# Later filter spectra and taps in the Hyena mixer, a gate in four parts, and weight splits behind the router's input

**Profiler page.** The page is one execution under the profiler, slowest core; times in us unless marked ns, Lnnn a source line. Parts: engine busy times, 40 slices in busy tenths (PEclk is TensorE's granted clock), DMA queues, the critical chain, the costliest instruction groups (busy, mean ns, idle before and its releaser), DMA issues.

```text
span 1704.7 us, 29236 instructions
## 1 busy us (share of the span) xinstructions
PE 1630.5 (96%) x12167; PEld 1510.5 (89%) x12167; DVE 1137.3 (67%) x1558; ACT 762.9 (45%) x888; POOL 11.5 (1%) x25
## 2 busy tenths in 40 slices
PE   6999999999999889999999999999999999999997
PEld 3899778899998677899998999988989999999996
DVE  6956794777788567655467265766456556888886
ACT  2422363455334231566334246444333433666664
POOL 0000000000000000000001000000000000000000
PEclk9899999999999999999999799999989999999999
DMA  8444342366776321255565344323433454788882
GB/s 339 163 161 166 131 149 103 129 240 251 269 273 216 113 99 50 99 179 190 196 225 199 141 174 148 142 106 122 149 106 122 174 193 144 301 300 303 298 305 111
DMA packets 43512, 310.23 MB, mean 182 GB/s; under 512 B 5239, under 2 KB 5624, under 8 KB 6984
## 3 DMA queue, kind: packets, MB, share of 16 engines
q1 hardware_dynamic: 41760, 301.75, 48.3%
q0 software_dynamic: 1248, 5.72, 1.0%
q10 hardware_dynamic: 392, 1.12, 0.2%
HBM read 307.53 MB, written 1.05 MB: 181 GB/s over the span
## 4 chain that ended last, share of the span: by engine, by line
PE 81%; DVE 11%; ACT 4%; issue 2%; DMA 1%; ACTq 0%; SPq 0%; DVEq 0%
PE ps L632 15%; PE ps L634 14%; PE ps L633 14%; PE ps L638 4%; PE ps L640 4%; PE ps L639 4%; DVE wlo L1948 2%; DVE macc L1961 2%; ACT whi L1462 2%; PE ps L879 1%; PE ps L719 1%; PE ps L1327 1%; PE ps L720 1%; PE ps L721 1%; PE ps L697 1%
## 5 line engine op out<-in xcount | busy, mean ns | idle before, releaser
L1948 DVE TENSOR_TENSOR wlo<-raw,whi 128x2048 fp32r<-128x2048 f32 x218 | 497.8, 2288 | 266.6 <-ACT whi L1462 265.9
L1462 ACT ACTIVATE whi<-raw 128x2048 fp32r<-128x2048 f32 x218 | 415.8, 1910 | 202.8 <-PE ps L634 153.2
L632 PE MATMUL ps<-uhi,whi 128*128 128x256 f32 x1488 | 431.8, 290 | 3.0 <-DVE wlo L1948 2.4
L633 PE MATMUL ps<-uhi,wlo 128*128 128x256 f32 x1488 | 425.9, 286 | 0.0
L634 PE MATMUL ps<-ulo,whi 128*128 128x256 f32 x1488 | 425.5, 286 | 0.0
L632 PEld LDWEIGHTS ps<-uhi,whi 128*128 128x128 f32 x1488 | 290.4, 195 | 10.0 <-issue 6.7
L633 PEld LDWEIGHTS ps<-uhi,wlo 128*128 128x128 f32 x1488 | 290.5, 195 | 1.0 <-issue 1.0
L634 PEld LDWEIGHTS ps<-ulo,whi 128*128 128x128 f32 x1488 | 290.3, 195 | 0.0
L632 PE MATMUL ps<-hid_hi,whi 128*128 128x256 f32 x512 | 146.2, 285 | 1.6 <-ACTq L1648 1.6
L634 PE MATMUL ps<-hid_lo,whi 128*128 128x256 f32 x512 | 144.8, 283 | 0.0
L633 PE MATMUL ps<-hid_hi,wlo 128*128 128x256 f32 x512 | 144.8, 283 | 0.0
(11 more groups left out here) (474 smaller groups left out, 3043.3 us busy)
## 6 DMA issues: line engine op xcount, KB each, us to landing
raw<-weights_in SPq DMA_DIRECT2D x258, 1024.0 KB, 4.8
y<-weights_in SPq DMA_DIRECT2D x18, 1024.0 KB, 5.4
mstart<-mod_start_in SPq DMA_DIRECT2D x4, 2048.0 KB, 20.5
w1c<-cmp_w_in POOLq DMA_DIRECT2D x1, 2048.0 KB, 12.6
h<-x_in SPq DMA_DIRECT2D x1, 1024.0 KB, 8.7
ctx<-ctx_in SPq DMA_DIRECT2D x1, 1024.0 KB, 19.6
y<-decay_in ACTq DMA_DIRECT2D x1, 1024.0 KB, 4.7
out<-y SPq DMA_DIRECT2D x4, 256.0 KB, 2.1
```

Source lines behind the costliest of these rows:

```text
L632: mm(o, w0, x0, start=first, stop=False, **kw)
L633: mm(o, w1, x0, start=False, stop=False, **kw)
L1462: fn(whi[:, sl, :], raw_at(i) if n is None else raw[:, sl, :], ACT.Copy).then_inc(s("hi_ready"), 1)
L1948: tt(wlo[:, sl, :], raw_at(i) if n is None else raw[:, sl, :], f32(whi[:, sl, :]), ALU.subtract).then_inc(s("lo_ready"), 1)
```

**Timings so far.**

| What | Value |
|---|---|
| Median of three runs | 1702.21 us (1701.27 to 1705.74) |
| The profiled execution | 1706.5 us, its span 1704.7 us |
| TensorE busy | 1630.5 us, 96% of the span |
| VectorE busy | 1137.3 us, 67% |
| ScalarE busy | 762.9 us, 45% |
| Chain that ended last | TensorE 81%, VectorE 11%, ScalarE 4% |
| One split of a chunk | ScalarE 1910 ns, VectorE 2288 ns |
| Granted clock, mean of the span | 0.977 |
| Granted clock from 571.0 to 577.5 us | 0.58 |
| Granted clock from 613.5 to 619.0 us | 0.69 |
| Granted clock from 1271.4 to 1279.5 us | 0.50 |

**Task.**

```python
# Hyena: short convolution, long convolution by spectra, gates, projection
z = depthwise_conv(u @ w_in + b_in, w_short, b_short)
x0, x1, v = jnp.split(z, 3, axis=-1)
h_fwd, h_bwd = hyena_filters(u.shape[1], fw1, fb1, fw2, fb2, ffreq, fw_out)
v = v * x1
v = two_sided_fft_conv(v, h_fwd, h_bwd) + v * d_bias
return (v * x0) @ w_out + b_out
...
# before the experts: output projection, residual, RMS norm, router over 4 groups of 4 experts
```

**Modification.** Spectra of the first half move from behind steps 4 and 5 to behind steps 5 and 6, with their stores. Taps of the second half move from steps 5 and 6 to 6 and 7 on TensorE, and from 6 and 7 to 7 and 8 on VectorE. The transposes of v move from behind steps 7 and 9 to behind 8 and 10, and both spectra of the second half stand behind step 10. The gate with x0 and its high and low parts are done in four parts instead of two. Ahead of the experts, the splits of the chunks with g = 2 and g = 3 stand behind the high and low parts of the router's input, on ScalarE and on VectorE.

```diff
-        "normed": [(t, 2 if t in ("hy", "merged") else 4) for t in normed_inputs + ["final"]],
+        "normed": [(t, 2 if t == "merged" else 4) for t in normed_inputs + ["final"]],
...
                 if g in (1, 2):
                     filter_taps(0, g - 1)
-                if g in (4, 5):
-                    filter_spec(0, g - 4)
                 if g in (5, 6):
-                    filter_taps(1, g - 5)
-                if g in (7, 9):
+                    filter_spec(0, g - 5)
+                if g in (6, 7):
+                    filter_taps(1, g - 6)
+                if g in (8, 10):
+                    turn_v(g - 8)
                     turn_v(g - 7)
-                    turn_v(g - 6)
-                if g in (8, 9):
-                    filter_spec(1, g - 8)
+                if g == 10:
+                    for kind in range(2):
+                        filter_spec(1, kind)
...
-                if g in (5, 6):
-                    store_spec(0, g - 5)
-                if g in (9, 10):
-                    store_spec(1, g - 9)
+                if g in (6, 7):
+                    store_spec(0, g - 6)
+                if g == 10:
+                    store_spec(1, 0)
                 if g in (8, 10):
                     turned(g - 8)
                     turned(g - 7)
-            for half in range(2):
-                a = slice(4 * half, 4 * half + 4)
-                act.wait_ge(*nth("hy", "normed", half + 1))
-                fn(uhi[:, a, :], hv[:, a, :], ACT.Copy).then_inc(s("hi"), 1)
+                if g == 10:
+                    store_spec(1, 1)
+            high("hy", hv, uhi)
...
             for g in range(4):
                 product(I_WO + g)
-                if g:
+                if 0 < g < 3:
                     split(I_WO + g - 1 + RING)
...
             high("moe_in", y, uhi)
-            split(I_WO + 3 + RING)
+            for g in (2, 3):
+                split(I_WO + g + RING)
...
-                if g in (6, 7):
-                    taps_of(1, g - 6)
+                if g in (7, 8):
+                    taps_of(1, g - 7)
...
-            for half in range(2):
-                for m in range(4):
-                    k = 4 * half + m
+            def low_conv(c):
+                dve.wait_ge(*nth("hy", "hi", c + 1))
+                a = slice(2 * c, 2 * c + 2)
+                tt(ulo[:, a, :], hv[:, a, :], f32(uhi[:, a, :]), ALU.subtract).then_inc(s("lo"), 1)
+
+            for c in range(4):
+                for k in (2 * c, 2 * c + 1):
                     dve.wait_ge(s("conv"), k + 1)
-                    ins = stt(hv[:, k, :], hv[:, k, :], pcol("hy_bias", k, 1), ps[:, CONV_BANKS[half][m], 0:T], ALU.mult, ALU.add)
+                    ins = stt(hv[:, k, :], hv[:, k, :], pcol("hy_bias", k, 1), ps[:, CONV_BANKS[k // 4][k % 4], 0:T], ALU.mult, ALU.add)
                     ins.then_inc(s("conv_taken"), 1)
-                dve.wait_ge(s("conv_taken"), 4 * half + 4)
-                a = slice(4 * half, 4 * half + 4)
+                dve.wait_ge(s("conv_taken"), 2 * c + 2)
+                a = slice(2 * c, 2 * c + 2)
                 tt(hv[:, a, :], hv[:, a, :], hx0[:, a, :], ALU.mult).then_inc(s("normed"), 1)
-            low("hy", hv, uhi, ulo)
+                if 0 < c < 3:
+                    low_conv(c - 1)
+            for c in (2, 3):
+                low_conv(c)
...
                 ins.then_inc(s("h"), 1)
+                if g < 2:
+                    split(I_WO + g + RING)
                 if g < 3:
-                    split(I_WO + g + RING)
                     add_quarter("moe_in", g)
...
             low("moe_in", y, uhi, ulo)
-            split(I_WO + 3 + RING)
+            for g in (2, 3):
+                split(I_WO + g + RING)
```

**After the run.** Run time went down by 1.2%.

The changed kernel takes 1686.53 us (median of four runs, 1682.70 to 1687.81) where the kernel before takes 1702.22 us (four runs, 1701.27 to 1705.74). The medians lie 15.7 us apart. The ratio of the two is 0.9884 with a 95% interval of 0.9857 to 0.9910, so 15 to 24 us are gained, about 20 by the ratio's centre; the ratio of the two medians alone is 0.9908. The forecast was 1683 us, from 1677 to 1691.

The account below looks back on a forecast made before the run. TensorE was taken to bound the kernel where the change acts, busy 96% of the span. Gains of 12 + 0.8 + 7, about 19.5 us, were to take 1702.2 to 1683 us, range 1677 to 1691.

Parts of the forecast that it names:

- The main cause: Hyena steps: TensorE waits 9.0 us for VectorE's weighted taps, and the slower spectra behind cost another 2.9 and 2.0 us.
- that term: Hyena steps: 12 us gained, not the full 13.9 us, as the lowered clock is partly inside the wait.
- No new wait: Hyena steps: TensorE should run from step 4 to step 11 without a wait; a returned one costs up to 4 us.
- The gate in four parts: Gate with x0: splitting it in four takes away TensorE's 0.8 us wait for `uhi`.
- The step that failed: Ahead of the experts: without a split before it, the last quarter's sum comes about 5.5 us earlier; 7 us net gained.
- The wait of TensorE for the routing chain: After the first expert chunk: faster TensorE meets VectorE's 6.7 us serial routing chain and waits some 3 to 4 us.

**Why the prediction was right in its sum, and where its steps missed.**

The kernel went from 1702.2 to 1686.5 us; forecast were 1683 us and 1677 to 1691. Point by point:

- **The main cause was named and is shown.** TensorE waited twice 4.5 us in the Hyena steps for VectorE's weighted taps, and the spectra behind each wait ran at a lowered clock (6.29 and 5.40 us for work of 3.43 us). The change moves the first of these spectra one step of matmuls later; at the second place it moves the taps one step and their spectra two. With this order alone the kernel took 1689.1 us against 1704.7, and its stretch from the norm ahead of the Hyena mixer to the first product with the spectra shrank from 119.04 to 105.25 us, as in the full change (105.26).
- **The size of that term was put at 12 us and measured 13.8.** The prediction took part of the slow clock to be inside the waits already. It is not: 9.0 us of waits and 4.8 us of slow spectra add up to the 13.8 us. With the waits filled by ten idle matmuls each, and nothing else changed, the stretch lost 4.3 us although the spectra still came behind the taps.
- **No new wait came up in steps 4 to 11, as forecast.** VectorE had the taps ready in time: it finished those of the second half at 610.0 us, and the first spectrum that needs them started at 612.8 us.
- **The gate in four parts** was put at 0.8 us, the wait for the high part, and measured 1.05 us: the stretch behind the first product is 47.87 us with it and 48.92 us without it.
- **The step that failed lies ahead of the experts: the gain there was put at 7 us and measured 4.8.** The sum of squares came early, 3.7 instead of 8.8 us behind the square of the residual's third quarter (5.1 us, where 5.5 were forecast). What failed is the step from there: the norm's square root on ScalarE was taken to follow the sum. It stood in ScalarE's queue behind the rounding of the router's weights, whose loads GpSimd issues only when the last projection chunk is used, and it waited 2.1 us for them. With the root ahead of that wait it started 1.9 us earlier, but with the weights' low part behind the whole norm the stretch from that square to the first expert's first gated product was no shorter (39.68 us where the changed kernel has 38.76). With the low part right behind the reciprocal it shrank to 37.13 us, 1.6 us less than in the changed kernel.
- **The wait of TensorE for the routing chain was put at 3 to 4 us and is 0.6, but the chain did set this stretch.** The prediction let TensorE run through the router at full clock and reach the end of the chain early. The clock fell again, to 0.59 from 1250.2 to 1256.8 us, in the router's matmuls, so TensorE came later and waited less; 6.6 us at 0.59 instead of 1.00 are 2.7 us by estimate. VectorE's routing steps began right behind its two splits, 1.2 us after the router's last matmul had ended, and TensorE still waited for their end. So by the trace the slow clock stood mostly where TensorE would otherwise have waited.
- **The terms add up to 19.8 us ("about 19.5"), and the three stretches that the change touches measure 19.7.** 2.0 us too little at Hyena and 2.2 us too much at the experts nearly cancel, so the closeness of the total is luck. The experts' 4.8 us are also the least certain part: with the code of before that stretch took 43.6 us in three traces and 40.3 us in a fourth, in which the clock fell later. The medians differ by 15.7 us; stretches that the change does not touch vary by several us between runs of the same code.

On the clock, the Trainium skill says in "TensorE: Matmul & The Clock Gate", section "What's actually happening", that "the default state is throttled, and activity releases the throttle." The two runs with filled waits agree for the Hyena steps: idle matmuls alone brought the spectra from 6.29 and 5.40 us to 3.70 us and, with more of them, to 3.43 us. Ahead of the experts activity did not keep the clock up: it fell to 0.59 over 6.6 us in which TensorE was busy throughout, 3 us behind a wait of 1.0 us, and to 0.62 in a run that had no such wait. There the measurement decides.

On the last of the four loads that held the root, the Trainium skill says in "DMA: Bandwidth & Descriptors", section "Anatomy of one DMA — SWDGE (gpsimd) path", that a transfer has a fixed cost of about 2.0 us beside bytes at 436 GB/s; by that page the estimate for this load, 137 KB of constants, is 2.3 us. The trace of the changed kernel has 3.31 us from issue to landing, and the measurement decides.

**What to carry to other kernels.**

Put the consumer of another engine's result a whole unit of work behind the point where the result is due, and check the slack against that engine's queue; here a wait of 4.5 us cost its length and then 2.0 to 2.9 us of slow matmuls behind it, and both came back together. When an operation is taken out of a queue, list everything else that the next link waits for, loads by their issue time included: here the second holder, not the first, set the gain. Compare a stretch over several traces of the same code before its difference is put down to an edit. Before you fill a wait with idle work, read the cost of one call and not of one row's instruction: a call here was two instructions, and 18 calls took 7.8 us where 4.0 were meant.

**What the runs showed of the hardware.**

The clock can fall while TensorE shows no idle time. In the changed kernel with ScalarE's root ahead of the load and the weights' low part behind the reciprocal, the windows are (bounds, length, busy us and instructions of PE, PEld, DVE, ACT and POOL, granted clock, DMA share, GB/s):

```profile
1246.00:1250.00 4.00, 4.00 (x24) 3.59 (x22) 3.97 (x9) 1.45 (x3) 0.00 (x0) 1.00 0.01 2
1250.00:1256.00 6.00, 6.00 (x46) 6.00 (x46) 5.91 (x8) 5.82 (x5) 0.00 (x0) 0.81 0.00 0
1256.00:1262.00 6.00, 6.00 (x35) 6.00 (x35) 5.28 (x25) 0.70 (x4) 0.00 (x0) 0.62 0.87 332
```

TensorE is busy throughout, and its groups from 1246 to 1256 us (mean ns of one behind the busy time) show with what:

```profile
L1226 PE MATMUL ps<-wrlo,uhi 128*128 128x20 f32 x16 | 3.6, 258 | 0.0
L1225 PE MATMUL ps<-wrhi,uhi 128*128 128x20 f32 x16 | 3.6, 257 | 0.0
L1228 PE MATMUL ps<-wrhi,ulo 128*128 128x20 f32 x16 | 2.9, 318 | 0.0
```

These are the router's matmuls of 20 columns. What the engine did before the clock fell was these, without a wait. That their small width is what lowers the clock was not tested.

The same code is also granted the clock differently. Ahead of the experts the code of before took 43.56 to 43.60 us in three traces and 40.29 us in a fourth; the last sixteen router instructions took 3.41 us in the kernel before and 1.79 us in that one. What decides when the clock falls there stays open. The start varies too: the root of Hyena's input norm came between 524.37 and 532.32 us in eight traces whose code is the same up to there. The fastest of them was granted a clock of 1.00 over the first 60 us, the slowest and both kernels of the comparison 0.94. The clock of these 60 us is not the whole account: traces with 0.94 there came to that root between 527.58 and 532.32 us.
